# Strided half-column products and adds in the inversion of the odd mixer's triangles

## What was changed

A view `half_blocks` cuts 64 columns into blocks of 2m and takes the left (0) or right (1) half of each block: 32 columns in runs of m. Z and the product for T are computed, and T is added, on the left halves; the product for TT, and its add, on the right halves. The weights of all products, the number of instructions, the waits and the mask of Z (still 64 columns of each head, L1529) stay as they are.

```diff
--- before.py
+++ after.py
@@ -362,6 +362,10 @@
     MB = sc["lw"].rearrange("p (f j m n) -> p f j m n", f=KM, j=2, m=2)
     MK = sc["L"].rearrange("p (f j m n) -> p f j m n", f=KM, j=2, m=2)
     Kh, Bh = Em, KK
+
+    def half_blocks(x, m, right):
+
+        return x.rearrange("p (h b r n) -> p h b r n", b=CHUNK // (2 * m), r=2, n=m)[:, :, :, right, :]
     TT, Tm, Zm = (sc[n].rearrange("p (h n) -> p h n", h=HEADS) for n in ("TT", "T", "Z"))
     WT = sc["WT"].rearrange("p (i f n) -> p i f n", i=2, f=KM)
     Sc, Slam = (sc[n].rearrange("p (f n) -> p f n", f=KM) for n in ("S", "Slam"))
@@ -1533,8 +1537,10 @@
                     q = (t * 5 + n) * 2 + hh
                     dve.wait_ge(sem("TZ_done"), q + 1)
                     if m < 32:
-                        v.tensor_tensor(half_heads("T", hh), half_heads("T", hh), bank[3 * hh + 1][:, 0:T], ADD)
-                    v.tensor_tensor(half_heads("TT", hh), half_heads("TT", hh), bank[3 * hh + 2][:, 0:T], ADD).then_inc(
+                        x = half_blocks(half_heads("T", hh), m, 0)
+                        v.tensor_tensor(x, x, half_blocks(bank[3 * hh + 1][:, 0:T], m, 0), ADD)
+                    x = half_blocks(half_heads("TT", hh), m, 1)
+                    v.tensor_tensor(x, x, half_blocks(bank[3 * hh + 2][:, 0:T], m, 1), ADD).then_inc(
                         sem("TT_ready"), 1)
             dve.wait_ge(sem("WT_done"), t + 1)
             v.tensor_copy(WT[:, 0], bank[6][:, 0:T].rearrange("p (f n) -> p f n", f=KM)).then_inc(
@@ -2331,8 +2337,9 @@
                     for x in range(4):
                         h = 4 * hh + x
                         for R in ROWS:
-                            last = pe_.matmul(bank[3 * hh][R, x * CHUNK:x * CHUNK + CHUNK], MB[R, h // 2, h % 2, 0, :],
-                                              Tm[R, h, :], start=True, stop=True)
+                            last = pe_.matmul(half_blocks(bank[3 * hh][R, x * CHUNK:x * CHUNK + CHUNK], m, 0)[:, 0],
+                                              MB[R, h // 2, h % 2, 0, :], half_blocks(Tm[R, h, :], m, 0)[:, 0],
+                                              start=True, stop=True)
                     last.then_inc(sem("Z_done"), 1)
                 if n_ == 0:
                     pe.wait_ge(sem("mk_raw"), t + 1)
@@ -2344,9 +2351,11 @@
                         xc = slice(x * CHUNK, x * CHUNK + CHUNK)
                         if m < 32:
                             for R in ROWS:
-                                pe_.matmul(bank[3 * hh + 1][R, xc], TT[R, h, :], Zm[R, h, :], start=True, stop=True)
+                                pe_.matmul(half_blocks(bank[3 * hh + 1][R, xc], m, 0)[:, 0], TT[R, h, :],
+                                           half_blocks(Zm[R, h, :], m, 0)[:, 0], start=True, stop=True)
                         for R in ROWS:
-                            last = pe_.matmul(bank[3 * hh + 2][R, xc], Zm[R, h, :], TT[R, h, :], start=True, stop=True)
+                            last = pe_.matmul(half_blocks(bank[3 * hh + 2][R, xc], m, 1)[:, 0], Zm[R, h, :],
+                                              half_blocks(TT[R, h, :], m, 1)[:, 0], start=True, stop=True)
                     last.then_inc(sem("TZ_done"), 1)
 
             def hcol(f, j):
```

## The computation

```python
def step(state, inp):
    r_t, w_t, k_t, v_t, a_t, b_t = inp
    sa = jnp.einsum('bhvk,bhk->bhv', state, a_t)
    state = (state * w_t[:, :, None, :] + sa[..., None] * b_t[:, :, None, :]
             + v_t[..., None] * k_t[:, :, None, :])
    return state, jnp.einsum('bhvk,bhk->bhv', state, r_t)
...
_, y = lax.scan(step, state0, xs)
```

## Where the time went without the edit

| | |
|---|---|
| median of three runs | 1571.84 us (1567.98 to 1571.85) |
| profiled execution, its own time | 1565.76 us |
| its span | 1563.9 us |
| TensorE matmul busy | 1479.5 us (95%) |
| TensorE weight load busy | 1411.6 us (90%) |
| VectorE busy | 585.7 us (37%) |
| mean granted clock | 0.967 |
| chain that ended last | PE 88%, DVE 8%, ACT 2% |
| Z products (L2334) run | 507.8 to 562.7 us of the span |

### Its profile

How to read it: one execution, slowest core, us unless ns; L and a number is a source line. 1 busy time by engine, 2 the same in 40 slices (tenths; PEclk the granted TensorE clock), 3 DMA queues, 4 the chain that set the end, 5 groups by cost and what they waited for, 6 DMA issues and landing times.

```text
span 1563.9 us, 46349 instructions
## 1 busy us (share of the span) xinstructions
PE 1479.5 (95%) x21697; PEld 1411.6 (90%) x21697; DVE 585.7 (37%) x1336; ACT 268.2 (17%) x463; POOL 23.0 (1%) x25
## 2 busy tenths in 40 slices
PE   7898999997986799899999999999999999999997
PEld 6666999997864788799999999999999999999996
DVE  6933554445467642242133113113122212231234
ACT  3323443344235211200100000000000000000001
POOL 0000000000001210000000000000000000000000
PEclk9998999998996999899999999999999999999998
DMA  9141555353320017399999999999999999999990
GB/s 316 31 149 42 215 188 203 117 201 122 141 88 1 3 32 307 116 387 403 372 402 402 407 399 388 397 400 403 408 401 384 402 401 404 406 398 369 406 359 29
DMA packets 137011, 430.06 MB, mean 275 GB/s; under 512 B 9962, under 2 KB 13140, under 8 KB 136692
## 3 DMA queue, kind: packets, MB, share of 16 engines
q1 hardware_dynamic: 133536, 420.59, 70.0%
q10 hardware_dynamic: 2708, 4.40, 0.8%
q0 software_dynamic: 576, 2.10, 0.3%
HBM read 423.27 MB, written 3.80 MB: 273 GB/s over the span
## 4 chain that ended last, share of the span: by engine, by line
PE 88%; DVE 8%; ACT 2%; issue 1%; DMA 0%; ACTq 0%; SPq 0%; DVEq 0%
PE bank L2519 37%; PE bank L2517 19%; PE bank L2114 4%; PE bank L2116 4%; PE bank L2115 4%; PE bank L2184 3%; PE bank L2089 2%; PE bank L1858 1%; PE bank L2496 1%; PE bank L2102 1%; PE bank L2024 1%; PE bank L2107 1%; DVE xnT L1070 1%; PE bank L2349 1%; PE bank L2347 1%
## 5 line engine op out<-in xcount | busy, mean ns | idle before, releaser
L2519 PE MATMUL bank<-ring,yT 128*32 128x128 f32 x5760 | 632.9, 273 | 0.0
L2517 PE MATMUL bank<-ring,yT 128*32 128x384 f32 x5760 | 631.8, 490 | 1.1 <-ACT yT L981 1.1
L2519 PEld LDWEIGHTS bank<-ring,yT 128*32 128x32 f32 x5760 | 628.7, 110 | 0.0
L2519 PE MATMUL bank<-ring,arena 128*32 128x128 f32 x2304 | 258.4, 274 | 0.0
L2517 PE MATMUL bank<-ring,arena 128*32 128x384 f32 x2304 | 258.0, 494 | 0.0
L2519 PEld LDWEIGHTS bank<-ring,arena 128*32 128x32 f32 x2304 | 253.0, 111 | 0.7
L1713 DVE STREAM_TRANSPOSE arena<-arena 32x192 f32<-32x192 f32 x384 | 142.0, 370 | 145.6 <-PE bank L2519 140.6
L1764 DVE TENSOR_TENSOR arena<-arena,bank 128x384 f32<-128x384 f32 x56 | 28.9, 551 | 418.4 <-PE bank L2519 277.7
L2116 PE MATMUL bank<-arena_r,ring_r 128*128 128x256 f32 x608 | 171.7, 282 | 0.0
L2517 PEld LDWEIGHTS bank<-ring,yT 128*32 128x32 f32 x5760 | 155.8, 108 | 1.3 <-ACT yT L981 1.3
L2114 PE MATMUL bank<-arena_r,ring_r 128*128 128x256 f32 x528 | 148.0, 280 | 1.2 <-DVE arena_r L1311 1.2
(11 more groups left out here) (462 smaller groups left out, 1288.8 us busy)
## 6 DMA issues: line engine op xcount, KB each, us to landing
ring<-in_moe_w_gate SPq DMA_DIRECT2D x56, 2048.0 KB, 11.7
ring<-in_moe_w_up SPq DMA_DIRECT2D x56, 2048.0 KB, 11.9
ring<-in_moe_w_down SPq DMA_DIRECT2D x56, 2048.0 KB, 11.6
ring<-in_ffn_w_gate SPq DMA_DIRECT2D x5, 2048.0 KB, 7.8
ring<-in_ffn_w_up SPq DMA_DIRECT2D x5, 2048.0 KB, 8.2
ring<-in_ffn_w_down SPq DMA_DIRECT2D x5, 2048.0 KB, 8.6
ring<-in_o_w_in SPq DMA_DIRECT2D x5, 2048.0 KB, 7.7
ring<-in_e_w_in SPq DMA_DIRECT2D x4, 2048.0 KB, 16.5
```

Of the source, the lines that this page charges most:

```text
L2517: pe_.matmul(b[QUAD[m], 0:FM], x(m), w[:, 0:FM], start=start, stop=stop, skip_group_check=True)
L2519: last = pe_.matmul(b[QUAD[3], P * m:P * m + P], x(m), w[:, FM:FB], start=start and m == 0, stop=stop, skip_group_check=True)
```

## Timing with the edit

The kernel now needs 1.2% more time.

The kernel with the change takes 1589.04 us (median of four runs, 1586.04 to 1591.68) against 1570.43 us before (four runs): a ratio of 1.0123, with an interval of 1.0099 to 1.0147, or 19 us slower. The forecast was 1569.0 us, within 1561 to 1572.

What follows compares the result with a forecast made beforehand. TensorE and VectorE taking turns in the levels were taken to bound the changed part, with weight loads setting the products' pace; shorter adds and drain save 2.3 + 0.3 = 2.6 us, giving 1569.0 us, between 1561 and 1572.

Steps and rivals of the forecast that it cites:

- The levels lie on the path to the end, and what happens there arrives there: Inversion levels: the 3.40 us loop lies wholly in the chain of waits, so savings there should reach the end.
- The pace of the products is set by their weight load, so halving the columns does not change it: Levels' products: 2-column instructions with 128x128 weights still take 0.12 us; half the weight columns, an estimated 0.06 us.
- The weights stay, so the pace stays, about 0.03 us between instructions: Levels' products on TensorE: unchanged weights keep one instruction starting every 0.03 us, 0.06 us per array quarter.
- The drain shortens by 0.03 us: Last product before the adds: its drain shortens by half of 0.06 us, 0.03 us.
- The adds save 0.13 us each: VectorE's T and TT adds, 0.42 + 0.34 us of a level's chain: half the elements save 0.13 us each.
- The forecast's own sum: Whole kernel: 0.29 us at eight levels and 0.16 us at the last ones, 2.3 + 0.3 = 2.6 us saved.
- If streaming sets the pace, 1560 us: Levels' 896 instructions: up to 0.015 us back each, 13 us, 9 on the chain; one chance in four.
- The strongest way to slower: columns in short runs stream slowly, 1582 us: Levels' products: runs of two or four make instructions 1.5 times as long, 13 us more, less 2.6; slower 0.07.

## Afterwards

### Why the prediction was wrong

The outcome, 1589.0 against 1570.4 us, has one main cause: with 32 columns in place of 64, TensorE's granted clock was 0.50 and not 1.00 (1.2 and not 2.4 GHz) in nearly all of the levels of the inversion: in the first tile it fell where before it had not, in the second it stayed low where before it had come back, and it stayed low into the state steps behind each tile. An instruction took 53 ns where it had taken 29, and 18.5 of the 20.0 us that the stretch around the levels grew lie in the levels (12.6) and the state steps behind them (5.9). With the same adds, the same strides and all 64 columns streamed the kernel took 1569.5 us and kept the full clock in the first tile's levels; with the products cut into contiguous pieces of 32 columns, twice as many and none strided, the clock fell as well and the kernel took 1634 us.

Point by point:

- *The levels lie on the path to the end, and what happens there arrives there.* Right. The stretch around the levels grew by 20.0 us and the span by 20.3.
- *The pace of the products is set by their weight load, so halving the columns does not change it.* That the columns do not set the pace is right, at either clock. That the weight load does is the reading that fits, but no run changed the weights. Instructions of 32 columns started every 29 ns at full clock and every 53 ns at half clock; before the change those of 64 columns did the same at both. The Trainium skill, in "TensorE: Matmul & The Clock Gate", section "LDWEIGHTS (loading the stationary operand)", gives a load as its weight columns / 1.2 ns, so an estimate of 53 ns for 64 columns. The trace is near that at full clock: the products go by turns to two quarters of the array, so each quarter has 58 ns for an instruction. At half clock it has 107, twice the page's figure, and the measurement decides.
- *The weights stay, so the pace stays, about 0.03 us between instructions.* This is the step that failed: in the changed levels the pace was 53 ns. It took the full clock for granted, and no rival of the prediction had another clock. A reading by which the columns end long before the next weights are in should have led to the question of what the shorter stream does to the clock, and the profile of before already had the price: early in the second tile the clock was 0.50, and sixteen Z instructions there took 1.12 us where others took 0.68.
- *The drain shortens by 0.03 us.* Sixteen Z instructions took 0.66 instead of 0.68 us at full clock, so 0.02. In the changed kernel it was lost in the clock.
- *The adds save 0.13 us each.* Right in size: with only the adds halved, and all products of 64 columns as before, the two adds took 0.29 and 0.21 us of the chain in place of 0.42 and 0.34, and a level's loop went from 3.40 to 3.14 us. In that kernel's time, 0.11% less with an interval from 0.28% less to 0.06% more, it cannot be told from nothing. (The forecast's own sum, 1571.84 less 2.6 us, gives 1569.2 and not 1569.0 us; nothing hangs on it.)
- *If streaming sets the pace, 1560 us.* Excluded by the 29 ns with 32 columns.
- *The strongest way to slower: columns in short runs stream slowly, 1582 us.* The direction came true by another mechanism, and 10 us were priced where 19 were measured: 64 columns in the same runs of two started every 29 ns, and that kernel was no slower than before.

The same page of the Trainium skill, section "What's actually happening", says that the clock is throttled by default and that activity releases it. The traces show a release: in the second tile of the kernel before, the clock rose from 0.50 to 1.00 after about 5.5 us of 64-column products, and with only the Z products halved it fell for about 3.5 us in the first tile and came back. They also show what the profile's busy columns do not tell: both TensorE rows stood at 4.00 of 4.00 us with the clock at 0.50, and with 32 columns in every product it was not released in over 20 us.

The second tile also shows that the loss outlasts its cause. Before, the clock was low in the first 5.5 us of that tile's levels and then came back under 64-column products. After, it stayed low through 23 us of levels, and the state steps behind them, which the change does not touch, took 15.3 instead of 10.6 us. Behind the first tile's levels the clock came back after about 3 us, behind the second's after about 10; why these differ is not shown.

What is not settled: why short instructions lower the clock, and whether they would do so without a wait ahead of them, for in all three kernels with products of 32 columns the first tile's fall came within 2 us of a wait of TensorE for VectorE. Nor whether the T and TT products could be halved on some levels only without loss; it was not tried. And the change was not run with its clock held up by added work.

### What to carry to other kernels

Before columns are taken out of a matmul, compare its length with that of a similar one that has almost no columns: where the two are near, the columns do not set the pace and the removal buys nothing there. Then ask what the removal does to TensorE's clock, for a stage with the same instructions at the same pace, but shorter streams, can fall to half its clock while the profile calls it fully busy. Halve the work of the engine that hands over (the adds here, 0.26 us of a 3.40 us loop), and in a stage like this one leave the columns of the matmuls alone: taking them from a third of the products gained nothing (1569.4 us), taking them from all cost 19 us.

### What the runs showed of the hardware that was not expected

- With 32 columns instead of 64 in the levels' instructions the granted clock fell from 1.00 to 0.50 in the first tile, where it had held, and stayed at 0.50 to the end of each tile's levels (21 and 23 us), with PE and PEld both shown busy all the time.
- At 1.2 GHz an instruction with 64x64 float32 weights takes 53 ns (products by turns in two quarters of the array) with 32 or with 64 columns; at 2.4 GHz 29 ns with either.
- Runs of two float32 columns with gaps of two, as moving operand and as output in PSUM, cost TensorE nothing visible (29 ns an instruction, clock 1.00); VectorE's strided adds of 128 columns took 0.28 to 0.29 us, against 0.42 us for the 256 plain columns.
